# Feed-forward block of a decoder layer: tokens transposed on the host, two weight units multiplied directly, row scales applied behind the gate product

### Which function is being tuned?

```python
def rmsnorm(x, g):
    return x * lax.rsqrt(jnp.mean(x * x, axis=-1, keepdims=True) + EPS) * g

def swiglu(x, w_gate, w_up, w_down):
    return (jax.nn.silu(x @ w_gate) * (x @ w_up)) @ w_down

# D = 1024, SEQ = 1024, D_FF = 2816, MEM_LEN = 256, all float32
f = swiglu(rmsnorm(h, ffn1_pre_g), ffn1_w_gate, ffn1_w_up, ffn1_w_down)
h = h + 0.5 * rmsnorm(f, ffn1_post_g)          # the change acts up to here
# then: one input projection split into a causal gating group (SGU, its norm and
# bias are the "gate constants") and stick-breaking attention; output projection;
# cross-attention into mem; a second SwiGLU; a last rmsnorm
```

### What does the change do?

The host also hands in the tokens transposed, in four blocks (`x_t`), and the gain and the SGU bias already turned. The kernel scales the transposed blocks by the gain alone, splits them, and multiplies units 0 and 1 directly from them; the seven-product scheme starts at unit 2. The row tiles are still loaded, for their squares only; the scales come in two steps of four tiles. They are laid out on a diagonal, spread over the partitions by one matmul with ones (`spread_rstd`), and applied to every gate quarter before Silu; the up half stays unscaled and the scale enters the norm behind the down product through `x_ratio`. A few extra matmuls without a use of their result stand ahead of and between the first blocks. The SGU constants are loaded ahead of norm1.

```diff
--- before.py
+++ after.py
...
-        products = [(1, 1)]
-        for u in range(1, UNITS):
+        products = [(2, 1)]
+        for u in range(2, UNITS):
...
+        X_BLOCKS = ("b11", "b12", "b21", "b22")
+        FIRST_BANKS = {(0, 0): 3, (1, 0): 6, (0, 1): 5, (1, 1): 7}
+        SECOND_BANKS = {(0, 0): 4, (1, 0): 0, (0, 1): 1, (1, 1): 2}
+        FIRST_PARTS = [(c, t) for t in range(2) for c in range(2)]
+        SPREAD_BANKS = (2, 3)
...
+            def x_pair_load(n):
+                if n >= 2:
+                    sp.wait_ge(norm0["sum_h"], 2 * (n - 1))
+                for t in (2 * n, 2 * n + 1):
+                    sp.dma_start(x_rows[:, t % 4, :], x_in[t * P:(t + 1) * P, :]).then_inc(x_pair[n % 2], 16)
...
+            def x_block_load(b, k, done):
+                h, t = divmod(b, 2)
+                sp.dma_start(block_raw(b)[:, k, :], a["x_t"][t][:, NK // 2 * h + k.start:NK // 2 * h + k.stop, :]).then_inc(done, 16)
...
-            x_tile_load(0)
-            sp.dma_start(gain_pre[:, :], a["ffn1_pre_g"].broadcast_to((P, D))).then_inc(norm0["gains"], 16)
-            for n in range(1, 4):
-                x_tile_load(n)
...
+            every = slice(0, NK // 2)
+            sp.dma_start(gain_cols[:, :], a["ffn1_pre_g"]).then_inc(first_pieces, 16)
+            unit_half(0, 0, first_pieces)
+            x_block_load(0, slice(0, 2), x_block[0])
+            x_block_load(0, slice(2, 4), x_pair[1])
+            x_block_load(1, every, x_block[1])
+            unit_half(0, 1, unit_full[0])
+            for b in range(2, 4):
+                x_block_load(b, every, x_block[b])
             unit_load(1)
-            sp.dma_start(sgu_bc[:, 0, :], a["sgu_norm_g"][0].rearrange("(o g) d -> o (g d)", o=1)
-                         .broadcast_to((P, SW))).then_inc(mix["const"], 16)
-            sp.dma_start(sgu_bc[:, 1, :], a["sgu_norm_b"][0].rearrange("(o g) d -> o (g d)", o=1)
-                         .broadcast_to((P, SW))).then_inc(mix["const"], 16)
-            sp.dma_start(small[:, 0:G], a["sgu_b_s"][0].rearrange("g t -> t g"),
-                         allow_slow_non_contiguous=True).then_inc(mix["const"], 16)
+            sp.wait_ge(x_pair[1], 16)
+            for n in range(2):
+                x_pair_load(n)
+            unit_load(2)
+            for n in range(2, 4):
+                x_pair_load(n)
+            sp.wait_ge(norm0["sum_h"], NT)
...
+            def row_scales(half):
+                col = slice(NT + 4 * half, NT + 4 * half + 4)
+                pool.wait_ge(norm0["sum_h"], 4 * half + 4)
+                after(pool, pool.tensor_scalar(sums[:, col], sums[:, col], 1.0 / D, EPS, ALU.mult, ALU.add))
+                pool.tensor_tensor(rstd[:, col], sums[:, col], half_pow[:, 0:4], ALU.pow).then_inc(norm0["rstd_h"], 1)
+            row_scales(0)
+            pool.wait_ge(norm0["x_scaled"], 3 * (NK // 2))
+            pool.wait_ge(norm0["t_raw"], 2)
+            pool.tensor_tensor(b22_raw[:, :, :], b22_raw[:, :, :], b12_raw[:, :, :], ALU.subtract).then_inc(norm0["t3"], 1)
+            row_scales(1)
+            pool.wait_ge(norm0["rstd_h"], 2)
+            pool.tensor_tensor(x_ratio[:, :], rstd[:, NT:2 * NT], rstd[:, NT:2 * NT], ALU.mult).then_inc(norm0["rstd_h"], 1)
...
+                pool.wait_ge(norm0["rstd_h"], 3)
                 pool.wait_ge(norm1["sum_y"], NT + m + 1)
+                after(pool, pool.tensor_scalar(left_half, left_half, right_half, x_ratio[:, t:t + 1], ALU.add, ALU.mult))
                 after(pool, pool.tensor_scalar(left_half, left_half, 1.0 / D, EPS, ALU.mult, ALU.add))
-                after(pool, pool.tensor_scalar(left_half, right_half, 1.0 / D, left_half, ALU.mult, ALU.add))
-                pool.tensor_tensor(rstd[:, t:t + 1], left_half, half_pow[:, 0:1], ALU.pow).then_inc(norm1["rstd_y"], 1)
...
+            def block_hi(b):
+                act.wait_ge(x_block[b], 16)
+                for k in range(NK // 2):
+                    act.activation(block_raw(b)[:, k, :], block_raw(b)[:, k, :], ACT.Copy, scale=block_gain(b, k))\
+                       .then_inc(norm0["x_scaled"], 1)
+                    act.wait_ge(norm0["x_scaled"], NK // 2 * (b - 1) + k + 1)
+                    act.activation(block_part(b, 0)[:, k, :], block_raw(b)[:, k, :], ACT.Copy).then_inc(norm0["hi"], 1)
...
+            def row_copied(t):
+                act.wait_ge(norm0["spread"], t + 1)
+                act.activation(x_rstd[:, t * HALF:(t + 1) * HALF], bank(SPREAD_BANKS[t]), ACT.Copy).then_inc(norm0["row"], 1)
...
+            first_left_hi(0, 0)
+            first_left_hi(0, 2)
+            b11_hi()
+            block_hi(1)
+            first_left_hi(0, 1)
+            first_left_hi(0, 3)
+            for b in range(2, 4):
+                block_hi(b)
             for b in range(4):
-                act.activation(by_tiles(first_left(b, 0)), unit_block(0, b // 2, b % 2), ACT.Copy)\
-                   .then_inc(ffn["first_hi"], 1)
+                first_left_hi(1, b)
+            for t in range(4):
+                x_square(t)
+            act.wait_ge(norm0["t_raw"], 2)
+            t_hi("t2", t_raw("t2"))
+            t_hi("t1", t_raw("t1"), -1.0)
+            for t in range(4, 6):
+                x_square(t)
+            row_copied(0)
+            for t in range(6, NT):
+                x_square(t)
+            for q in range(2):
+                next_left_hi(q)
+            act.wait_ge(norm0["t_raw"], 3)
+            t_hi("t4", t_raw("t4"))
             first_gate(0)
             first_gate(1)
-            act.wait_ge(norm0["normed"], NT)
-            for q in range(2):
+            row_copied(1)
+            for q in range(2, 4):
                 next_left_hi(q)
-            def gate_in_place(c, i, quarter):
-                act.wait_ge(ffn[c], 2 * i)
-                act.activation(gate_act[:, quarter, :], gate_act[:, quarter, :], ACT.Silu).then_inc(ffn["gate"], 1)
             first_gate(2)
             first_gate(3)
-            for q in range(2, AHEAD):
-                next_left_hi(q)
+            act.wait_ge(ffn["first"], 8)
+            act.wait_ge(norm0["t3"], 1)
+            t_hi("t3", b22_raw[:, :, :])
...
+            def minus_t1_raw():
+                for k in range(NK // 2):
+                    dve.wait_ge(norm0["x_scaled"], k + 1)
+                    op_done = dve.scalar_tensor_tensor(t_raw("t1")[:, k, :], block_raw(0)[:, k, :], block_gain(0, k),
+                                                       b12_raw[:, k, :], ALU.mult, ALU.subtract)
+                op_done.then_inc(norm0["t_raw"], 1)
...
+            for n in range(4):
+                first_left_lo(1, n)
+            dve.wait_ge(norm0["t_raw"], 1)
+            dve.tensor_tensor(t_raw("t2"), b22_raw[:, :, :], t_raw("t1"), ALU.add).then_inc(norm0["t_raw"], 1)
+            dve.wait_ge(norm0["t_raw"], 2)
+            dve.tensor_tensor(t_raw("t4"), block_raw(2), t_raw("t2"), ALU.subtract).then_inc(norm0["t_raw"], 1)
+            dve.wait_ge(norm0["t_raw"], 3)
+            def diagonal(half):
+                dve.wait_ge(own_result, CONSTANT_STEPS)
+                if half:
+                    dve.wait_ge(norm0["spread"], half)
+                dve.wait_ge(norm0["rstd_h"], half + 1)
+                for j in range(4):
+                    t = 4 * half + j
+                    done = dve.tensor_scalar(diagonals[:, j * P:(j + 1) * P], ident[:, :], rstd[:, NT + t:NT + t + 1], None, ALU.mult)
...
+            def first_scaled(t):
+                dve.wait_ge(norm0["row"], t + 1)
+                for c in range(2):
+                    dve.tensor_tensor(gate_act[:, 2 * c + t, :], bank(FIRST_BANKS[c, t]), x_rstd[:, t * HALF:(t + 1) * HALF],
+                                      ALU.mult).then_inc(ffn["scaled"], 1)
...
+            diagonal(0)
+            t_lo("t2", 1, t_raw("t2"))
+            t_lo("t1", 2, t_raw("t1"), -1.0)
+            first_scaled(0)
+            diagonal(1)
             for q in range(2):
                 next_left_lo(q)
-            at = slice(OWN // 2 * P, (OWN // 2 + 1) * P)
-            for m, name in enumerate(("t1", "t2", "t3", "t4")):
-                dve.wait_ge(norm0["t_hi"], 4 * (PAIRS - 1) + m + 1)
-                dve.tensor_tensor(right(name, 1)[:, :, at], by_tiles(t_place(PAIRS - 1)[:, m, :]),
-                                  right(name, 0)[:, :, at].bitcast(F32), ALU.subtract).then_inc(norm0["t_last"], 1)
-            for q in range(2, AHEAD):
+            t_lo("t4", 3, t_raw("t4"))
+            first_hid(0)
+            first_hid(1)
+            first_scaled(1)
+            for q in range(2, 4):
                 next_left_lo(q)
+            first_hid(2)
+            first_hid(3)
+            t_lo("t3", 4, b22_raw[:, :, :])
...
+                if p in HID_ORDER and not is_up:
+                    scale = x_rstd[:, t * HALF:(t + 1) * HALF]
+                    if p in QUARTER:
+                        dve.wait_ge(ffn[done], u - 1)
```

(137 more changed lines are left out.)

342 lines of the change are left out of this document (122 added, 220 removed).

### What does the profiler show before the change?

How to read it: one execution, slowest core, us unless ns; L and a number is a source line. 1 busy time by engine, 2 the same in 40 slices (tenths; PEclk the granted TensorE clock), 3 DMA queues, 4 the chain that set the end, 5 groups by cost and what they waited for, 6 DMA issues and landing times.

```text
span 1014.5 us, 12129 instructions; the slowest of 8 cores (1009.9 to 1014.5 us)
## 1 busy us (share of the span) xinstructions
PE 981.2 (97%) x4696; PEld 812.9 (80%) x4696; DVE 610.0 (60%) x559; ACT 477.0 (47%) x623; POOL 331.1 (33%) x284
## 2 busy tenths in 40 slices
PE   3999999999999999999999999999999999999996
PEld 2988788878888888878888888888877788877885
DVE  5895555655555455447463516776374478569885
ACT  6742332333333333344454315653463476468773
POOL 3787687687736426403000000542000002010000
PEclk9999999999999999999999999999999999999998
DMA  8236677676633233276995527432562189999940
GB/s 259 74 116 237 250 280 251 237 277 219 224 138 114 85 113 114 84 237 230 299 307 193 204 83 249 138 132 94 166 208 83 56 290 294 328 344 326 329 148 21
DMA packets 55017, 198.71 MB, mean 196 GB/s; under 512 B 5424, under 2 KB 5936, under 8 KB 45488
## 3 DMA queue, kind: packets, MB, share of 16 engines
q1 hardware_dynamic: 53376, 192.70, 55.8%
q10 hardware_dynamic: 1584, 5.24, 2.0%
HBM read 157.03 MB, written 40.89 MB: 195 GB/s over the span
## 4 chain that ended last, share of the span: by engine, by line
PE 76%; DMA 11%; POOL 6%; DVE 3%; ACT 2%; issue 1%; SPq 1%; ACTq 0%; POOLq 0%
PE ps L1596 23%; PE ps L1598 23%; PE ps L1597 23%; DMA down_steps<-down_raw 5%; DMA down_raw<-in_ffn_w_down 5%; POOL down_sums L672 4%; DMA unit_raw<-in_ffn_w_gate 2%; PE ps L1840 1%; PE ps L1859 1%; PE ps L1851 1%; PE ps L1726 1%; SPq L486 1%; POOL block_sums L625 1%; POOL rights L632 0%; DVE ring_def_r L1169 0%
## 5 line engine op out<-in xcount | busy, mean ns | idle before, releaser
L1596 PE MATMUL ps<-rights,left_ring 128*128 128x512 f32 (+1 forms) x636 | 243.6, 383 | 3.6 <-ACT sum L869 1.7
L1597 PE MATMUL ps<-rights,left_ring 128*128 128x512 f32 (+1 forms) x636 | 242.8, 382 | 0.0
L1598 PE MATMUL ps<-rights,left_ring 128*128 128x512 f32 (+1 forms) x636 | 242.8, 382 | 0.0
L1596 PEld LDWEIGHTS ps<-rights,left_ring 128*128 128x128 f32 x636 | 119.9, 189 | 28.7 <-DVE left_ring L1235 2.6
L1598 PEld LDWEIGHTS ps<-rights,left_ring 128*128 128x128 f32 x636 | 119.8, 188 | 22.8
L1597 PEld LDWEIGHTS ps<-rights,left_ring 128*128 128x128 f32 x636 | 119.8, 188 | 22.7
L1235 DVE TENSOR_TENSOR left_ring<-block_sums,left_ring 128x512 fp32r<-128x512 f32 x84 | 84.2, 1010 | 48.8 <-ACT left_ring L822 48.6
L1235 DVE TENSOR_TENSOR left_ring<-unit_raw,left_ring 128x512 fp32r<-128x512 f32 x63 | 66.8, 1062 | 58.1 <-ACT left_ring L822 58.1
L822 ACT ACTIVATE left_ring<-unit_raw 128x512 fp32r<-128x512 f32 x63 | 39.0, 630 | 120.1 <-PE ps L1598 48.6
L625 POOL TENSOR_TENSOR block_sums<-unit_raw 128x512 f32<-128x512 f32 x42 | 61.8, 1472 | 55.4 <-DVE left_ring L1235 51.8
L822 ACT ACTIVATE left_ring<-block_sums 128x512 fp32r<-128x512 f32 x84 | 52.5, 626 | 38.3 <-PE ps L1598 33.6
(11 more groups left out here) (418 smaller groups left out, 2265.5 us busy)
## 6 DMA issues: line engine op xcount, KB each, us to landing
ring_def<-down_steps SPq DMA_DIRECT2D x25, 512.0 KB, 7.0
unit_raw<-in_ffn_w_gate SPq DMA_DIRECT2D x22, 512.0 KB, 7.3
unit_raw<-in_ffn_w_up SPq DMA_DIRECT2D x22, 512.0 KB, 6.6
down_raw<-in_ffn_w_down SPq DMA_DIRECT2D x11, 1024.0 KB, 6.6
down_steps<-down_sums SPq DMA_DIRECT2D x11, 1024.0 KB, 5.7
down_steps<-hid_sums SPq DMA_DIRECT2D x11, 768.0 KB, 5.1
ring_def<-in_ffn_w_gate_up SPq DMA_DIRECT2D x7, 1024.0 KB, 12.0
ring_gh<-down_steps SPq DMA_DIRECT2D x12, 512.0 KB, 7.2
```

The source lines that it names most:

```text
L1596: pe.matmul(dst, lh, rh, start=first, stop=False, skip_group_check=read_on_the_way)
L1597: pe.matmul(dst, lh, rl, start=False, stop=False, skip_group_check=read_on_the_way)
L1598: return pe.matmul(dst, ll, rh, start=False, stop=last, skip_group_check=read_on_the_way)
```

### How fast was the old version?

| | |
|---|---|
| time, median of 3 runs | 1035.25 us (1018.09 to 1160.56) |
| the profiled execution's own time | 1016.25 us |
| its span, slowest core (all cores 1009.9 to 1014.5) | 1014.5 us |
| PE busy | 981.2 us (97%) |
| DVE, ACT, POOL busy | 610.0, 477.0, 331.1 us |
| chain that ended last | PE 76%, DMA 11%, POOL 6%, DVE 3% |
| PE by 40ths of the span, in tenths | 3999999999999999999999999999999999999996 |

### What did the forecast say?

TensorE bounds the kernel; products start near 9.5 us, plus 41.7 matmuls, 0.9 extra, 2 spreads and 4 stalls, end near 58 instead of 73.7 us, so 1017 - 15 = 1002 us; range 993 to 1016 us.

### Faster or slower?

The kernel now needs 1.1% less time.

| | before | after |
|---|---|---|
| time, median | 1026.67 us (4 runs, lowest 1016.24) | 1005.99 us (4 runs, 1005.84 to 1006.99) |
| ratio of the comparison | | 0.9892, 95% interval [0.9875, 0.9910] |
| the profiled execution's own time | 1016.25 us | 1005.88 us |
| its span, slowest core | 1014.5 us (core 2) | 1003.9 us (core 6) |

The medians before, 1035.25 and 1026.67 us, hold executions disturbed by a lower TensorE clock on one die, which the ratio leaves out, and rows of later runs are read on undisturbed cores. The profiled pair differs by 10.4 us, the ratio says 1.1%.

The account below looks back on a forecast made before the run.

Parts of the forecast that it names:

- the start of real products: Unit 0 after the change: real products begin near 9.5 us, against a first matmul at 24.74 us before.
- What binds: Whole kernel: TensorE bounds it nearly everywhere, 981.2 us busy in 1014.5, with most of its idle time at the start.
- The pace: 512-column matmuls on TensorE: 0.217 us each, so two direct units of 2 x 96 matmuls take 41.7 us.
- The way between: Units 0 and 1, beside their matmuls: 0.9 us extra matmuls, 2 us for two spreads, 4 us of stalls.
- The second step of row scales: Direct units at the start: one of two sources of 4 us of stalls, as it needs all eight row tiles.
- the t1 work: VectorE at the start: unit 1's first split weights wait behind it, one of two sources of 4 us of stalls.
- Sum of the start: End of units 0 and 1: near 58 us instead of 73.7, so 15 to 16 us sooner.
- In steady state VectorE has room: Steady state: VectorE gets four more multiplies per gate unit and has room for them.
- norm1: Its longer GpSimd chain costs about 1 us.
- The extra matmuls: Between the first blocks on TensorE: they add 0.9 us.

### Why was the prediction right in kind and too high in size?

Forecast were about 1002 us, 1.5% less than before. The kernel became 1.1% faster (0.9892, [0.9875, 0.9910]; 1016.25 to 1005.88 us in the profiled pair). The main cause is that TensorE starts real products on its slowest core at 12.90 us instead of 24.74, because nothing has to be squared, scaled and transposed first. Of these 11.8 us, 12 more matmuls for a second direct unit take 2.7 us, and 9.0 us are left when the matmuls done by 75 us are counted. A second cause added 2.8 us: unit 3's weights no longer stand behind a store that waits for GpSimd. From the last seven-product unit to the end 1.3 us were lost.

The step that failed is the start of real products: forecast at 9.5 us, it came at 12.90 on the slowest core. The forecast was 6.5 us too high at the start, 2.8 us of that came back by a change that it did not see, and that is why the total is only 4 us off.

- **What binds.** That TensorE bounds the kernel nearly everywhere was right: it is busy for 980.8 us of 1003.9. That its idle time at the start is what can be won was right only in part. Idle time fell from 33.3 to 23.1 us, but 9.9 us of extra matmuls without use fill the gap: without them TensorE was busy for 973.8 us and idle for 30.6, at the same time. What was won is the time ahead of the first real product, whether TensorE idled in it or transposed.
- **The start of real products: the step that failed.** Forecast were 9.5 us, from the 5.0 us at which the first 0.5 MB used to land and 2 us for each further 0.5 MB. By the rates that it was taken from, 194 to 223 GB/s, 0.5 MB take 2.4 to 2.7 us and not 2. The larger error is the first landing: on the slowest core the weights were there at 8.1 us, the tokens 3.1 us later at 11.2, and the product started at 12.9, 3.4 us late; the other cores started from 10.2 us on. The rate of a full window was applied to the first pieces, whose bytes are not served alone: with the later loads held back until the first weights had landed, the eight cores started at 8.8 to 10.7 us. That did not pay, as on four of the cores TensorE then waited 0.95 to 2.57 us for the next tokens, and that kernel took 1007.87 us. Holding loads back moved the wait there and did not remove it, and no run had all its cores started by 9.5 us. Why the eight cores differ by up to 2.7 us was not tried.
- **The pace.** 0.217 us was read off a count of 46 in 10 us, in which a matmul more or less is 2%. The count of 443 in 100 us gives 0.226, over 192 matmuls 1.6 us.
- **The way between.** Forecast were 0.9 us for extra matmuls, 2 us for the spreads and 4 us of stalls, 6.9 us; from 12.90 to 75 us TensorE spent 62.1 us on 238 matmuls worth 53.7, so 8.4 us. Of these 1.1 us are extra matmuls, 2.2 us the spreads, and 4.4 us waits, the size forecast. The second step of row scales was named rightly, the t1 work cost only 0.3 us. The waits ahead of the two spreads were 1.30 and 2.10 us. In both, VectorE's four diagonal operations took long beside GpSimd operations, 5.11 and 2.91 us; with GpSimd made to wait for the diagonals each group took 0.87 or 0.88 us. The first wait then went. The second stayed at 2.0 us because GpSimd's delayed subtraction now held the row scales, so that it would go with the diagonals is worked out (2.91 less 0.88 us) and not shown. The trace shows who held whom: GpSimd's operation ran from 43.27 to 47.87 us, and VectorE's group begun at 43.43 ended at 48.54. The Trainium skill, page "SBUF — State Buffer", section "Who interferes with whom", says that VectorE and GpSimd share one pair of ports, and that for a VectorE operation in a mode that uses both ports whoever issues first gets the pair for its whole instruction; the trace agrees in who waited, and no row shows in which mode these operations ran.
- **Sum of the start.** 58.1 us was forecast for the end of the direct units; the next product started at 64.6. The 6.5 us are 3.4 of start, 1.6 of pace and 1.5 of the way between.
- **"In steady state VectorE has room", and no gain forecast there.** VectorE had room, but the forecast missed that the change also stores one unit later. In the kernel before, weights for unit 3 were issued at 73.9 us, behind a store that waits for GpSimd's sums (issued at 67.6) and a reload that waits until this store has landed (73.5). ScalarE sat 8.8 us for them, and TensorE waited 1.7 us in three places on the slowest core. With only that order changed, the kernel before took 0.9972 of its time ([0.9961, 0.9983]), 2.8 us less. In the changed kernel unit 4's weights still stand behind such a store, and come in time. For the forecast this gain was luck: without it the time would have come out near 1009 us and not at 1006.
- **norm1.** "About 1 us" of longer GpSimd chain: 1.3 us were lost from the last seven-product unit to the end, with waits of 0.33 and 0.44 us at norm1's transposes that were not there before. That the chain causes them was not tried.
- **The gate constants** were left out of the sum, rightly: the kernel before with them moved took 1017.62 us against 1017.68.
- **The extra matmuls** were counted as 0.9 us and took 1.1; without all 18 of them the kernel took the same time, 1005.98 us. Without them the first ten real matmuls, the first work TensorE had, started 0.43 us apart and the later ones 0.23, which fits the levels of 1.2 and 2.4 GHz. The Trainium skill, page "TensorE: Matmul & The Clock Gate", section "What's actually happening", describes a clock gate whose default is the lower level and which activity opens; the trace agrees. The kernel before paid the same: its first 15 real matmuls took 3.4 us on the slowest core where 15 at the later distance of 0.12 us take 1.8, some 1.5 us that the forecast did not count.
- **What faster runs with both repairs show.** With GpSimd waiting for the diagonals and the stores yet a unit later, the kernel took 1004.00 us (0.9872, [0.9856, 0.9887]). With the first alone it took 1006.61: a shorter start on cores whose data came late was lost to weights issued behind the store, at 78.7 us, and used at 89.6.

### What carries over to other kernels?

Take the time at which a launch's first data land from the slowest core, and ask when each of the first pieces lands: the first load's landing says little about the second, and holding later loads back moved the wait here. Do not read a gain off TensorE's idle time when the change also adds matmuls without use. Take a pace from a window long enough that one count more does not matter. When an in-order loading queue mixes loads with stores, ask for each load which store stands ahead of it and what that store waits for: here it was worth 2.8 us in the old kernel, and a repair of 2.3 us at the start brought no gain until the order was changed too.

### What did the runs show of the hardware?

- Four VectorE operations of 128 columns took 0.87 us alone and 5.11 us beside a GpSimd subtraction of 2048 columns. The other way round the same subtraction took 8.73 us instead of 4.60 while VectorE's splits, which read two operands, ran beside it and kept their 2.28 us each.
- The granted clock reads 1.00 from 13.2 to 17.2 us of the kernel without extra matmuls, where matmuls start 0.43 us apart, and 1.00 from 18 to 22 us, where it is 0.23: at the start the pace has to be read off the spacing. Later the column does show the lower level, as in the kernel with held loads, which has 0.50 from 16.4 to 19.4 us on core 3 at the same 0.43 us. Window rows of the kernel without extra matmuls, then of that one:

```profile
13.20:17.20 4.00, 3.97 (x9) 3.15 (x10) 2.35 (x4) 2.84 (x5) 0.00 (x0) 1.00 1.03 412
18.00:22.00 4.00, 4.00 (x19) 3.29 (x18) 2.83 (x5) 3.94 (x7) 0.00 (x0) 1.00 0.99 345
```

```profile
16.40:19.40 3.00, 3.00 (x8) 2.34 (x7) 0.69 (x1) 2.60 (x5) 0.00 (x0) 0.50 1.02 347
```

- The gap ahead of the second spread can cost more than its own 2.1 us. On core 1 of the changed kernel TensorE waited 2.09 us there, and from 58 to 60 us its granted clock was 0.53, matmuls starting 0.43 us apart; cores 0, 3 and 4 show the like, the slowest core, 6, does not.

- Busy DMA engines are no measure of delivery at the start: 0.67 busy moved 194 GB/s in the first 9 us before, 0.68 busy moved 114 GB/s after.
